# Two-layer diffusion backbone on 8 cores: a layer-norm's input ops issued per chunk behind the residual update, and its output ops issued per chunk behind the normalisation

## The chip, the cores and the metric

The kernel runs on the 8 cores of one Trainium2 chip, every core on its own tokens. The metric is the device time of one launch in microseconds (us), taken from the slowest core.

## The reference, cut to what matters

Two token groups pass through two layers. Each layer is a mixer (layer 0 attention, layer 1 a Conformer convolution) followed by a squared-ReLU MLP. Both are wrapped the same way, with D = 1024 features:

```
def modulate(x, shift, scale):
    return x * (1 + scale) + shift

def post_norm_update(x, sub_out, gate, g, b):
    return layer_norm(DN_ALPHA * x + gate * sub_out, g, b)

yp = post_norm_update(yp, op, g1p, ln1_g[i], ln1_b[i])
yp = post_norm_update(yp, sq_relu_mlp(modulate(yp, sh2p, sc2p), *mw), g2p, ln2_g[i], ln2_b[i])
```

The same lines follow for the sample tokens. So between any two sub-layers stand a residual update, a layer norm over the features and a modulation.

## The kernel before, in words

Activations lie feature-major: 1024 features are 8 chunks of 128 partitions, the tokens run along the free dimension. `R` holds the residual stream in f32, `H` the modulated bf16 input of the next sub-layer. Each core runs the program twice (`run_phase`): phase 0 for 1024 prompt tokens, in two tiles of 512; phase 1 for 1056 sample tokens, in three tiles of 352 until the convolution and in two tiles of 512 behind it.

The program is written as one list of operations per engine. `op` appends an operation to its engine's list and works out the semaphore waits from byte ranges; every engine runs its list strictly in program order. DMAs of weights go out on GpSimd's queue (POOL): four ring slots are refilled when `release` (line 349) is called, behind the last reader of the slot.

A sub-layer ends like this. `linear` (line 451) computes 8 output blocks m of a tile, 8 matmuls each; the "mm" pool has 4 PSUM banks, so TensorE can be at most 4 blocks ahead of whoever empties them. `accum` (line 461) empties a block with one VectorE (DVE) SCALAR_TENSOR_TENSOR into R. `layer_norm` (line 468) squares and copies the 8 chunks to bf16 on ScalarE (ACT), sums them over the features with 16 ones-matmuls, derives MEAN and RSTD with short DVE and ACT operations, and applies them with two DVE TENSOR_TENSOR per chunk (subtract the mean, multiply by RSTD). `prep` (line 439) then computes H from R with one ACT Identity per chunk and rescales R in place with one DVE TENSOR_SCALAR per chunk. The rescaling of a chunk overwrites what the Identity of that chunk reads, so it carries a wait on ACT.

`fin` (line 890) is `layer_norm` followed by `prep`. It is called at three places of each phase: behind attention's output projection "wo" (lines 896 to 901), at the end of layer 0's MLP through `on_done` (`mlp`, line 502), and behind the convolution's output projection "pw2" (lines 945 to 950). At "wo" and "pw2" the loop calls the fin of a tile only after the linear of the next tile. Inside the MLP, `stage2` calls it directly behind the tile's last block. `final` (line 953) is the layer norm behind layer 1's MLP, with no prep.

Of the kernel before, what the change touches and what calls it, by code (L numbers as in the profile page):

```python
# [5 lines left out]
F32 = mybir.dt.float32  # L6
BF16 = mybir.dt.bfloat16
# [250 lines left out]
def build_program():  # L258
# [177 lines left out]
    def cf(sub, cond, k, c):  # L436
        return COEF.ap[:, sub, cond, k, c:c + 1]

    def prep(sub, cond, a0, tw, src=None):
        for c in range(8):  # L440
            sv_ = R.v(c, a0, tw) if src is None else src.v(c, 0, tw)
            op("act", lambda h, c=c, sv_=sv_: h.activation(H.ap[:, c, a0:a0 + tw], sv_.ap, AF.Identity,
                                                           bias=cf(sub, cond, 1, c), scale=cf(sub, cond, 0, c)),
               reads=[sv_, COEF], writes=[H.v(c, a0, tw)])
        for c in range(8):
            sv_ = R.v(c, a0, tw) if src is None else src.v(c, 0, tw)
            op("dve", lambda h, c=c, sv_=sv_: h.tensor_scalar(R.ap[:, c, a0:a0 + tw], sv_.ap,
                                                              cf(sub, cond, 2, c), cf(sub, cond, 3, c), ALU.mult, ALU.add),
               reads=[sv_, COEF], writes=[R.v(c, a0, tw)])
# [8 lines left out]
                    reads=[slot, act.v(kc, a0, tw)], writes=[ps], inc=(kc == nk - 1))  # L458
            evac(m, ps)

    def accum(sub, cond, a0, tw):
        def ev(m, ps):
            op("dve", lambda h: h.scalar_tensor_tensor(R.ap[:, m, a0:a0 + tw], ps.ap, cf(sub, cond, 4, m), R.ap[:, m, a0:a0 + tw],
                                                       ALU.mult, ALU.add),
               reads=[ps, COEF, R.v(m, a0, tw)], writes=[R.v(m, a0, tw)])
        return ev

    def layer_norm(src, a0, tw, tmp_at, dst=None, copy_eng="act"):
        dst = src if dst is None else dst
        ZB = S.alloc([8, tw], BF16, at=tmp_at)  # L470
        ZQ = S.alloc([8, tw], BF16, at=tmp_at + 8 * tw * 2)
        MEAN = S.alloc([tw], F32, at=tmp_at + 16 * tw * 2)
        RSTD = S.alloc([tw], F32, at=tmp_at + 16 * tw * 2 + tw * 4)
        for c in range(8):
            op("act", lambda h, c=c: h.activation(ZQ.ap[:, c, :], src.ap[:, c, a0:a0 + tw], AF.Square),
               reads=[src.v(c, a0, tw)], writes=[ZQ.v(c, 0, tw)])
            if copy_eng == "act":
                op("act", lambda h, c=c: h.activation(ZB.ap[:, c, :], src.ap[:, c, a0:a0 + tw], AF.Copy),
                   reads=[src.v(c, a0, tw)], writes=[ZB.v(c, 0, tw)])
            else:  # L480
                op("pool", lambda h, c=c: h.tensor_copy(ZB.ap[:, c, :], src.ap[:, c, a0:a0 + tw]),
                   reads=[src.v(c, a0, tw)], writes=[ZB.v(c, 0, tw)])
        p1, p2 = bank("st", tw), bank("st", tw)
        for c in range(8):
            op("pe", lambda h, c=c: h.matmul(p1.ap, ONES.ap, ZB.ap[:, c, :], start=(c == 0), stop=(c == 7)),
               reads=[ONES, ZB.v(c, 0, tw)], writes=[p1], inc=(c == 7))
        for c in range(8):
            op("pe", lambda h, c=c: h.matmul(p2.ap, ONES.ap, ZQ.ap[:, c, :], start=(c == 0), stop=(c == 7)),
               reads=[ONES, ZQ.v(c, 0, tw)], writes=[p2], inc=(c == 7))
        op("dve", lambda h: h.tensor_scalar(MEAN.ap, p1.ap, 1.0 / D, None, ALU.mult), reads=[p1], writes=[MEAN])  # L490
        op("act", lambda h: h.activation(RSTD.ap, p1.ap, AF.Square, scale=1.0 / D), reads=[p1], writes=[RSTD])
        op("dve", lambda h: h.scalar_tensor_tensor(RSTD.ap, p2.ap, 1.0 / D, RSTD.ap, ALU.mult, ALU.subtract),
           reads=[p2, RSTD], writes=[RSTD])
        op("act", lambda h: h.activation(RSTD.ap, RSTD.ap, AF.Ln, bias=EPSC.ap[:, 0:1]), reads=[RSTD, EPSC], writes=[RSTD])
        op("act", lambda h: h.activation(RSTD.ap, RSTD.ap, AF.Exp, scale=-0.5), reads=[RSTD], writes=[RSTD])
        for c in range(8):
            op("dve", lambda h, c=c: h.tensor_tensor(dst.ap[:, c, a0:a0 + tw], src.ap[:, c, a0:a0 + tw], MEAN.ap, ALU.subtract),
               reads=[src.v(c, a0, tw), MEAN], writes=[dst.v(c, a0, tw)])
            op("dve", lambda h, c=c: h.tensor_tensor(dst.ap[:, c, a0:a0 + tw], dst.ap[:, c, a0:a0 + tw], RSTD.ap, ALU.mult),
               reads=[dst.v(c, a0, tw), RSTD], writes=[dst.v(c, a0, tw)])  # L500

    def mlp(l, sub, cond, tiles, on_done=None, stage_hook=None):
        HID = [S.alloc([8, 512], BF16, at=XBASE + i * 8192) for i in range(2)]
        HT = [S.alloc([512], F32, at=XBASE + 36864 + i * 2048) for i in range(3)]
        ht_rr = [0]
        work = [(f, t) for f in range(4) for t in tiles]
        slots = {}

        def stage1(i):
            f, (a0, tw) = work[i]  # L510
            if stage_hook is not None:
                stage_hook(i)
            if f not in slots:
                slots[f] = (need(f"w1_{l}_{f}"), need(f"w2_{l}_{f}"))
            hid = HID[i % 2]

            def ev(m, ps):
                ht = HT[ht_rr[0] % 3]
                ht_rr[0] += 1
                op("act", lambda h: h.activation(ht.ap[:, 0:tw], ps.ap, AF.Relu, bias=vcol(f"b1_{l}", f * 8 + m)),  # L520
                   reads=[ps, VEC], writes=[ht])
                op("dve", lambda h: h.scalar_tensor_tensor(hid.ap[:, m, 0:tw], ps.ap, vcol(f"b1_{l}", f * 8 + m), ht.ap[:, 0:tw],
                                                           ALU.add, ALU.mult),
                   reads=[ps, VEC, ht], writes=[hid.v(m, 0, tw)])
            linear(slots[f][0], 0, 8, H, a0, tw, ev)
            if i + 1 == len(work) or work[i + 1][0] != f:
                release(slots[f][0])

        def stage2(i):
            f, (a0, tw) = work[i]  # L530
            hid = HID[i % 2]
            ev = accum(sub, cond, a0, tw)
            for m in range(8):
                ps = bank("mm", tw)
                for kc in range(8):
                    op("pe", lambda h, ps=ps, m=m, kc=kc: h.matmul(
                        ps.ap, slots[f][1].ap[:, kc, m * 128:(m + 1) * 128], hid.ap[:, kc, 0:tw], start=(kc == 0), stop=(kc == 7)),
                        reads=[slots[f][1], hid.v(kc, 0, tw)], writes=[ps], inc=(kc == 7))
                ev(m, ps)
            if i + 1 == len(work) or work[i + 1][0] != f:  # L540
                release(slots[f][1])
            if f == 3 and on_done is not None:
                on_done(work[i][1])

        for i in range(len(work)):
            stage1(i)
            if i > 0:
                stage2(i - 1)
        stage2(len(work) - 1)
# [214 lines left out]
    def run_phase(ph):  # L764
        cond = ph
# [122 lines left out]
                    attn_core(B, j, qcol, nqw, qcol, kts)  # L888
        attn_flush()
        def fin(sub_next, t):  # L890
            layer_norm(R, t[0], t[1], LN_TMP)
            prep(sub_next, cond, t[0], t[1])

        coef(1, cond, 0, 3, 4, 5, "ln1_g0", "ln1_b0", "b2_0")
        so = need("wo")
        for i, (a0, tw) in enumerate(tiles):
            linear(so, 0, 8, H, a0, tw, accum(0, cond, a0, tw))
            if i > 0:
                fin(1, tiles[i - 1])
        release(so)  # L900
        fin(1, tiles[-1])
        def coefs_l1():
            coef(2, cond, 1, 0, 1, 2, "ln2_g0", "ln2_b0", "pw2_b")
            coef(3, cond, 1, 3, 4, 5, "ln1_g1", "ln1_b1", "b2_1")
# [38 lines left out]
                dma("sp", XSTAGE[ti].ap, xS[:, :, ti * 352:(ti + 1) * 352], writes=[XSTAGE[ti]])  # L943
        sp2 = need("pw2")
        for i, (a0, tw) in enumerate(own_tiles):
            linear(sp2, 0, 8, H, a0, tw, accum(2, cond, a0, tw))
            if i > 0:
                fin(3, own_tiles[i - 1])
        release(sp2)
        fin(3, own_tiles[-1])  # L950
        yout = yP if ph == 0 else yS

        def final(t):
            a0, tw = t
            layer_norm(R, a0, tw, LN_TMP)
            for c in range(8):
                op("act", lambda h, c=c: h.activation(R.ap[:, c, a0:a0 + tw], R.ap[:, c, a0:a0 + tw], AF.Identity,
                                                      bias=vcol("ln2_b1", c), scale=vcol("ln2_g1", c)),
                   reads=[R.v(c, a0, tw), VEC], writes=[R.v(c, a0, tw)])
            dma("sp", yout[:, :, a0 - own0:a0 - own0 + tw], R.ap[:, :, a0:a0 + tw], reads=R.vs(a0, tw))  # L960
# [126 lines left out]
```

How the kernel before makes its waits and increments, by code:

```python
                def body(h):  # L218
                    for waits, fn, inc in e.ops:
                        for sem, val in waits:
                            h.wait_ge(sem, val)
                        if fn is not None:
                            ins = fn(h)
                            if inc is not None:
                                ins.then_inc(inc[0], inc[1])
```

## Time and profile before

| | |
|---|---|
| median of 2 runs | 2461.07 us (2460.87 to 2461.28) |
| profiled execution | 2453.48 us, span of its slowest core (core 7) 2451.9 us |
| spans of the 8 cores | 2439.4 to 2451.9 us |
| busy share of the span | PE 76%, DVE 44%, ACT 39%, POOL 9% |

Almost every instruction is recorded at line 59, the helper through which `op` passes, so that lines tell nothing apart; instructions are told apart by engine, operation, shape and time. A row of the timeline merges neighbouring equal instructions: start, duration from the first start to the last end, engine, operation, output and input (partitions x elements), count, and in brackets the idle time before it on its engine with what ended it. Busy times of ACT and DVE instructions overlap at their edges when they follow each other closely.

### The profile page before, as it was taken

What the parts mean: (1) busy time and instruction counts of PE and PEld (TensorE: products, weight loads), DVE (VectorE), ACT (ScalarE), POOL (GpSimd) and SP (SyncE); (2) the same over time, 40 slices, a digit from 0 to 9 for tenths busy, and PEclk for the clock granted to TensorE, in tenths of its full rate; (3) what the DMA queues carried; (4) which work ended last, traced back from release to release, by engine and by line L of the source; (5) the groups of instructions that cost most, each with busy time, mean ns of one, the idle gap of its engine ahead of it and who ended that gap; (6) DMA issues with size and microseconds to landing.
All of it is one profiled execution on the core that took longest, in us unless ns stands there. A gap on an engine that the chain in (4) does not pass through costs nothing.

```text
span 2451.9 us, 34450 instructions; the slowest of 8 cores (2439.4 to 2451.9 us)
## 1 busy us (share of the span) xinstructions
PE 1868.0 (76%) x10872; PEld 964.8 (39%) x10872; DVE 1082.8 (44%) x2108; ACT 958.7 (39%) x1746; POOL 218.9 (9%) x316
## 2 busy tenths in 40 slices
PE   0475679897799559997497666679985997659995
PEld 0232234443377224443364222356653543214442
DVE  1234554346433554445432222654456234564445
ACT  0356441115244752115402666532244245652225
POOL 1000000000000100000234333000000001000000
PEclk9875779999899679999697565789997999769997
DMA  9677368864030011344305200114322110013401
GB/s 178 111 136 130 47 69 109 123 103 77 1 70 25 24 35 35 69 72 104 104 1 90 49 1 1 35 20 84 71 46 59 32 39 1 1 35 58 80 1 69
DMA packets 41086, 146.75 MB, mean 60 GB/s; under 512 B 3344, under 2 KB 20880, under 8 KB 27408
## 3 DMA queue, kind: packets, MB, share of 16 engines
q0 software_dynamic: 30608, 121.51, 29.6%
q1 hardware_dynamic: 10304, 23.04, 3.0%
q8 instruction: 95, 1.56, 0.3%
q14 instruction: 79, 0.65, 0.1%
HBM read 255.56 MB, written 10.49 MB: 109 GB/s over the span
## 4 chain that ended last, share of the span: by engine, by line
PE 65%; DVE 12%; ACT 8%; issue 5%; DMA 4%; another core or an unknown queue 3%; POOL 2%; DVEq 0%; ACTq 0%; SPq 0%; POOLq 0%
PE psarena L59 65%; DVE arena L59 12%; ACT arena L59 7%; DMA arena<-W 3%; POOL arena L59 2%; ACT L59 1%; DMA arena<-xH 0%; DVEq L221 0%; DMA yP<-arena 0%; POOL arena L204 0%; ACTq L221 0%; DMA arena<-cT 0%; SPq L204 0%; POOLq L221 0%
## 5 line engine op out<-in xcount | busy, mean ns | idle before, releaser
L59 PE MATMUL psarena<-arena 128*128 128x512 bf16 (+5 forms) x10872 | 1868.0, 334 | 561.8 <-ACT arena L59 279.0
L59 PEld LDWEIGHTS psarena<-arena 128*128 128x128 bf16 (+1 forms) x10872 | 964.8, 101 | 1464.5 <-issue 778.1
L59 DVE SCALAR_TENSOR_TENSOR arena<-psarena,arena 128x512 f32<-128x512 f32 (+5 forms) x730 | 488.4, 677 | 649.5 <-PE psarena L59 374.0
L59 ACT ACTIVATE arena<-arena 128x512 bf16<-128x512 f32 (+9 forms) x1062 | 559.1, 557 | 428.5 <-DVE arena L59 189.4
L59 ACT ACTIVATE arena<-psarena,arena 128x512 f32<-128x512 f32 (+1 forms) x328 | 207.9, 637 | 735.1 <-PE psarena L59 546.3
L59 ACT ACTIVATE arena<-psarena 128x512 bf16<-128x512 f32 (+5 forms) x334 | 164.9, 531 | 302.2 <-PE psarena L59 219.2
L59 DVE TENSOR_TENSOR arena<-psarena,arena 64x256 bf16<-64x256 f32 (+5 forms) x304 | 146.9, 484 | 296.3 <-ACT arena L59 203.0
L59 DVE TENSOR_TENSOR arena<-arena 128x512 f32<-128x512 f32 (+3 forms) x440 | 228.8, 554 | 59.4 <-ACT arena L59 37.5
L204 POOL DMA_DIRECT2D arena<-W x118 | 67.9, 584 | 1596.4 <-PE psarena L59 1595.0
L59 DVE TENSOR_SCALAR arena<-arena 128x128 bf16<-128x128 f32 (+4 forms) x422 | 136.0, 359 | 155.1 <-PE psarena L59 100.6
L59 POOL TENSOR_TENSOR arena<-arena 128x512 bf16<-128x512 bf16 (+3 forms) x124 | 116.2, 951 | 220.0 <-ACT arena L59 132.3
L59 DVE TENSOR_SCALAR arena<-psarena,arena 128x2 f32<-128x2 f32 (+2 forms) x144 | 45.6, 335 | 112.5 <-PE psarena L59 103.7
L59 POOL CAST arena<-arena 128x256 bf16<-128x256 f32 x64 | 27.6, 467 | 253.5 <-DVE arena L59 232.1
L59 ACT ACT_TABLE_LOAD x22 | 28.2, 1283 | 19.0 <-DVE arena L59 15.0
L59 DVE TENSOR_SCALAR arena<-psarena 128x512 f32<-128x512 f32 (+2 forms) x26 | 14.8, 569 | 44.3 <-PE psarena L59 44.3
L59 DVE COPY arena<-psarena 64x512 f32<-64x512 f32 (+1 forms) x16 | 8.8, 554 | 35.4 <-ACT arena L59 35.4
L59 DVE MEMSET arena<- 128x8 f32 (+4 forms) x8 | 15.3, 1908 | 5.2 <-issue 3.6
L59 POOL MEMSET arena<- 128x2048 bf16 (+2 forms) x3 | 5.2, 1719 | 25.6 <-ACT arena L59 21.4
L59 DVE COPY arena<-arena 128x8 f32<-128x8 f32 x12 | 4.0, 334 | 1.4 <-DVE arena L59 0.3
L59 DVE SCALAR_TENSOR_TENSOR arena<-arena 128x8 f32<-128x8 f32 x6 | 1.0, 168 | 0.8 <-DVE arena L59 0.3
L204 POOL DMA_DIRECT2D arena<-vctx x1 | 0.9, 892 | 0.1
L204 POOL DMA_DIRECT2D arena<-masks x1 | 0.7, 672 | 0.9 <-POOLq L259 0.9
(5 smaller groups left out, 0.9 us busy)
## 6 DMA issues: line engine op xcount, KB each, us to landing
arena<-W POOLq DMA_DIRECT2D x114, 1024.0 KB, 13.2
arena<-xS SPq DMA_DIRECT2D x3, 1408.0 KB, 6.7
arena<-xP SPq DMA_DIRECT2D x2, 2048.0 KB, 84.3
yP<-arena SPq DMA_DIRECT2D x2, 2048.0 KB, 9.2
yS<-arena SPq DMA_DIRECT2D x2, 2048.0 KB, 7.2
arena<-xH SPq DMA_DIRECT2D x1, 2048.0 KB, 11.8
arena<-rope SPq DMA_DIRECT2D x1, 1536.0 KB, 16.6
arena<-W POOLq DMA_DIRECT2D x4, 256.0 KB, 28.1
```

The costliest lines, as they stand in the source:

```text
L59: return lambda h: getattr(h, name)(*a, **k)
L204: e.ops.append((waits, lambda h: h.dma_start(out=out, in_=in_), (slot.sem, 16)))
```

## The change

`accum` gets `ln_pre`: behind the DVE update of block m it issues the square and the copy of chunk m (`ln_pre_chunk`), and `layer_norm` leaves them out (`pre_done`). `layer_norm` gets `post(c)`, called behind the two DVE operations of chunk c; `fin` passes `prep_chunk`, which issues the Identity and the rescaling of that chunk there. At "wo" and "pw2" the fin of a tile is called directly behind its own linear. `conv_post` keeps the old order, and `final` has no `post`.

```diff
+    def prep_chunk(sub, cond, a0, tw, c):
+        sv_ = R.v(c, a0, tw)
+        op("act", lambda h: h.activation(H.ap[:, c, a0:a0 + tw], sv_.ap, AF.Identity,
+                                         bias=cf(sub, cond, 1, c), scale=cf(sub, cond, 0, c)),
+           reads=[sv_, COEF], writes=[H.v(c, a0, tw)])
+        op("dve", lambda h: h.tensor_scalar(R.ap[:, c, a0:a0 + tw], sv_.ap, cf(sub, cond, 2, c), cf(sub, cond, 3, c), ALU.mult, ALU.add),
+           reads=[sv_, COEF], writes=[R.v(c, a0, tw)])
...
+    def ln_pre_chunk(src, c, a0, tw, tmp_at, copy_eng="act"):
+        ZB, ZQ, _, _ = ln_tmps(tw, tmp_at)
+        op("act", lambda h: h.activation(ZQ.ap[:, c, :], src.ap[:, c, a0:a0 + tw], AF.Square),
+           reads=[src.v(c, a0, tw)], writes=[ZQ.v(c, 0, tw)])
+        if copy_eng == "act":
+            op("act", lambda h: h.activation(ZB.ap[:, c, :], src.ap[:, c, a0:a0 + tw], AF.Copy),
+               reads=[src.v(c, a0, tw)], writes=[ZB.v(c, 0, tw)])
...
+    def accum(sub, cond, a0, tw, ln_pre=False):
         def ev(m, ps):
             op("dve", lambda h: h.scalar_tensor_tensor(R.ap[:, m, a0:a0 + tw], ps.ap, cf(sub, cond, 4, m), R.ap[:, m, a0:a0 + tw],
                                                        ALU.mult, ALU.add),
                reads=[ps, COEF, R.v(m, a0, tw)], writes=[R.v(m, a0, tw)])
+            if ln_pre:
+                ln_pre_chunk(R, m, a0, tw, LN_TMP)
         return ev
...
+        if not pre_done:
+            for c in range(8):
+                ln_pre_chunk(src, c, a0, tw, tmp_at, copy_eng)
...
                reads=[dst.v(c, a0, tw), RSTD], writes=[dst.v(c, a0, tw)])
+            if post is not None:
+                post(c)
...
-            ev = accum(sub, cond, a0, tw)
+            ev = accum(sub, cond, a0, tw, ln_pre=(f == 3))
...
         def fin(sub_next, t):
-            layer_norm(R, t[0], t[1], LN_TMP)
-            prep(sub_next, cond, t[0], t[1])
+            layer_norm(R, t[0], t[1], LN_TMP, pre_done=True, post=lambda c: prep_chunk(sub_next, cond, t[0], t[1], c))
...
-            linear(so, 0, 8, H, a0, tw, accum(0, cond, a0, tw))
-            if i > 0:
-                fin(1, tiles[i - 1])
-        release(so)
-        fin(1, tiles[-1])
+            linear(so, 0, 8, H, a0, tw, accum(0, cond, a0, tw, ln_pre=True))
+            if i == len(tiles) - 1:
+                release(so)
+            fin(1, tiles[i])
...
-            layer_norm(R, a0, tw, LN_TMP)
+            layer_norm(R, a0, tw, LN_TMP, pre_done=True)
```

The "pw2" loop is changed as the "wo" loop. Three places show how the instructions move.

DVE at "wo" of phase 0. The x16 are the residual updates of both tiles, the two rows behind them the mean and the variance, the x16 TENSOR_TENSOR the normalisation of a tile, the x8 TENSOR_SCALAR its rescaling. Before:

```order
L59 SCALAR_TENSOR_TENSOR arena<-psarena,arena 128x512 x16
L59 TENSOR_SCALAR arena<-psarena 128x512
L59 SCALAR_TENSOR_TENSOR arena<-psarena,arena 128x512
L59 TENSOR_TENSOR arena<-arena 128x512 x16
L59 TENSOR_SCALAR arena<-arena 128x512 x8
```

With the change the second tile's updates stand behind the first tile's fin, and each chunk's rescaling stands between its normalisation and that of the next chunk (the pair of rows comes 8 times a tile):

```order
L59 SCALAR_TENSOR_TENSOR arena<-psarena,arena 128x512 x8
L59 TENSOR_SCALAR arena<-psarena 128x512
L59 SCALAR_TENSOR_TENSOR arena<-psarena,arena 128x512
L59 TENSOR_TENSOR arena<-arena 128x512 x2
L59 TENSOR_SCALAR arena<-arena 128x512
...
L59 SCALAR_TENSOR_TENSOR arena<-psarena,arena 128x512 x8
```

DVE in a fin at the end of layer 0's MLP in phase 0, with what each instruction waits for (a wait on "dve" is on an earlier instruction of its own engine). Before, the last normalisation, the rescalings and the next tile's updates:

```order
L59 TENSOR_TENSOR arena<-arena 128x512
L59 TENSOR_TENSOR arena<-arena 128x512 [waits dve]
L59 TENSOR_SCALAR arena<-arena 128x512 [waits act] x7
L59 TENSOR_SCALAR arena<-arena 128x512 [waits dve,act]
L59 SCALAR_TENSOR_TENSOR arena<-psarena,arena 128x512 [waits pe] x8
```

With the change, two chunks:

```order
L59 TENSOR_TENSOR arena<-arena 128x512
L59 TENSOR_TENSOR arena<-arena 128x512 [waits dve]
L59 TENSOR_SCALAR arena<-arena 128x512 [waits dve,act]
L59 TENSOR_TENSOR arena<-arena 128x512
L59 TENSOR_TENSOR arena<-arena 128x512 [waits dve]
L59 TENSOR_SCALAR arena<-arena 128x512 [waits dve,act]
```

The wait of a rescaling on ACT stood behind all normalisations; now it stands ahead of the next chunk's.

PE at "wo" of phase 0, one piece of the difference. The x8 rows that wait for ACT are the 16 ones-matmuls of a tile; the pairs of rows with a wait on DVE are output blocks of the second tile's linear:

```order
-L59 MATMUL psarena<-arena 128x512 [waits dve]
-L59 MATMUL psarena<-arena 128x512 x7
 L59 MATMUL psarena<-arena 128x512 [waits act] x8
 L59 MATMUL psarena<-arena 128x512 x8
-L59 MATMUL psarena<-arena 128x512 [waits dve,act]
-L59 MATMUL psarena<-arena 128x512 [waits act] x7
```

The first tile's ones-matmuls now stand ahead of the second tile's linear, not behind it. ACT's list keeps its order; some of its waits are on other values.

## Rows read from the trace of the kernel before

**Rows 1.** The page: busy time of each engine; the chain that ended last.

```profile
PE 1868.0 (76%) x10872; PEld 964.8 (39%) x10872; DVE 1082.8 (44%) x2108; ACT 958.7 (39%) x1746; POOL 218.9 (9%) x316
...
PE 65%; DVE 12%; ACT 8%; issue 5%; DMA 4%; another core or an unknown queue 3%; POOL 2%; DVEq 0%; ACTq 0%; SPq 0%; POOLq 0%
```

**Rows 2.** Windows, core 7: stretch, length, busy us of PE, PEld, DVE, ACT, POOL; clock; DMA.

```profile
275.73:336.53 60.80, 31.98 (x128) 12.73 (x127) 38.34 (x63) 28.41 (x45) 3.68 (x5) 0.77 0.72 87
569.36:632.02 62.66, 33.45 (x136) 13.54 (x135) 45.87 (x65) 29.77 (x45) 1.05 (x2) 0.79 0.17 34
862.57:924.15 61.58, 31.48 (x128) 12.64 (x127) 38.34 (x63) 29.69 (x46) 1.07 (x2) 0.74 0.18 35
1538.94:1611.65 72.71, 37.38 (x208) 21.47 (x206) 48.16 (x113) 35.92 (x72) 1.12 (x2) 0.75 0.15 30
1809.67:1893.45 83.78, 48.25 (x280) 28.50 (x278) 56.75 (x106) 42.41 (x80) 2.11 (x4) 0.79 0.26 51
2132.51:2193.99 61.48, 31.39 (x128) 12.60 (x127) 38.32 (x63) 29.68 (x46) 1.07 (x2) 0.74 0.18 35
```

**Rows 3.** Timeline of "wo" in phase 0: last update, RSTD, first fin.

```profile
289.54 0.75 DVE L59 SCALAR_TENSOR_TENSOR arena<-psarena,arena 128x512 f32<-128x512 f32 x1 [0.97 <-PE psarena L59]
...
293.86 1.44 ACT L59 ACTIVATE arena<-arena 128x512 f32<-128x512 f32 x2 [1.21 <-DVE arena L59]
295.40 10.49 DVE L59 TENSOR_TENSOR arena<-arena 128x512 f32<-128x512 f32 x15 [1.04 <-ACT arena L59]
296.19 0.81 ACT L59 ACTIVATE arena<-arena 128x512 bf16<-128x512 f32 x1 [0.89 <-DVE arena L59]
...
305.81 3.74 DVE L59 TENSOR_SCALAR arena<-arena 128x512 f32<-128x512 f32 x8
```

**Rows 4.** Timeline of the MLP's end in phase 0: both tiles' fins.

```profile
570.20 1.15 ACT L59 ACTIVATE arena<-arena 128x512 bf16<-128x512 f32 x2 [0.58 <-DVE arena L59]
...
576.11 8.29 DVE L59 TENSOR_TENSOR arena<-arena 128x512 f32<-128x512 f32 x12 [1.04 <-ACT arena L59]
...
590.51 2.72 DVE L59 SCALAR_TENSOR_TENSOR arena<-psarena,arena 128x512 f32<-128x512 f32 x4
...
591.40 10.46 PE L59 MATMUL psarena<-arena 128*128 128x512 bf16 x39 [10.90 <-DVE arena L59]
...
607.22 10.49 DVE L59 TENSOR_TENSOR arena<-arena 128x512 f32<-128x512 f32 x15 [1.04 <-ACT arena L59]
```

**Rows 5.** Timeline of "pw2" in phase 0: ACT's table load.

```profile
880.68 1.28 ACT L59 ACT_TABLE_LOAD   x1 [1.13 <-DVE arena L59]
```

**Rows 6.** Timeline of the MLP's end in phase 1: fins of 352 tokens.

```profile
1814.95 7.98 DVE L59 TENSOR_TENSOR arena<-arena 128x352 f32<-128x352 f32 x15 [0.94 <-ACT arena L59]
1815.57 0.68 ACT L59 ACTIVATE arena<-arena 128x352 bf16<-128x352 f32 x1 [0.72 <-DVE arena L59]
...
1822.85 3.07 DVE L59 TENSOR_SCALAR arena<-arena 128x352 f32<-128x352 f32 x8
...
1860.15 8.35 PE L59 MATMUL psarena<-arena 128*128 128x352 bf16 x39 [8.91 <-DVE arena L59]
...
1872.85 7.98 DVE L59 TENSOR_TENSOR arena<-arena 128x352 f32<-128x352 f32 x15 [0.94 <-ACT arena L59]
```

**Rows 7.** Timeline of "wo" in phase 1: third fin, first MLP evacuations.

```profile
1595.56 7.99 DVE L59 TENSOR_TENSOR arena<-arena 128x352 f32<-128x352 f32 x15 [0.94 <-ACT arena L59]
...
1610.92 2.06 DVE L59 SCALAR_TENSOR_TENSOR arena<-psarena,arena 128x352 bf16<-128x352 f32 x4
```

**Rows 8.** Groups by shape: ACT in 70 to 110 us, DVE in 305.8 to 310.

```profile
L59 ACT ACTIVATE arena<-arena 128x512 bf16<-128x512 f32 x16 | 11.5, 800 | 84.7 <-DMA arena<-xP 84.7
...
L59 DVE TENSOR_SCALAR arena<-arena 128x512 f32<-128x512 f32 x8 | 3.7, 540 | 0.0
```

**Rows 9.** PE's waits for weights, 340 to 520 us; a window behind "wo" (columns of Rows 2).

```profile
PE psarena L59 <- DMA arena<-W: 8.2, 2, 6.5
...
334.00:376.00 42.00, 38.15 (x217) 17.68 (x218) 19.55 (x34) 9.64 (x15) 2.84 (x4) 0.90 0.43 58
```

More of the change, by code:

```diff
@@ L459, in linear, with ln_tmps @@
             evac(m, ps)
-    def accum(sub, cond, a0, tw):
+    def ln_tmps(tw, tmp_at):
+        ZB = S.alloc([8, tw], BF16, at=tmp_at)
+        ZQ = S.alloc([8, tw], BF16, at=tmp_at + 8 * tw * 2)
+        MEAN = S.alloc([tw], F32, at=tmp_at + 16 * tw * 2)
+        RSTD = S.alloc([tw], F32, at=tmp_at + 16 * tw * 2 + tw * 4)
+        return ZB, ZQ, MEAN, RSTD
+    def ln_pre_chunk(src, c, a0, tw, tmp_at, copy_eng="act"):
[5 more added lines that the diff above has]
+               reads=[src.v(c, a0, tw)], writes=[ZB.v(c, 0, tw)])
+        else:
+            op("pool", lambda h: h.tensor_copy(ZB.ap[:, c, :], src.ap[:, c, a0:a0 + tw]),
+               reads=[src.v(c, a0, tw)], writes=[ZB.v(c, 0, tw)])
+    def accum(sub, cond, a0, tw, ln_pre=False):
         def ev(m, ps):
@@ L465, in ev, with layer_norm @@
                reads=[ps, COEF, R.v(m, a0, tw)], writes=[R.v(m, a0, tw)])
+            if ln_pre:
+                ln_pre_chunk(R, m, a0, tw, LN_TMP)
         return ev
-    def layer_norm(src, a0, tw, tmp_at, dst=None, copy_eng="act"):
+    def layer_norm(src, a0, tw, tmp_at, dst=None, copy_eng="act", pre_done=False, post=None):
         dst = src if dst is None else dst
[L470 to L482, printed above, removed]
+        ZB, ZQ, MEAN, RSTD = ln_tmps(tw, tmp_at)
+        if not pre_done:
+            for c in range(8):
+                ln_pre_chunk(src, c, a0, tw, tmp_at, copy_eng)
         p1, p2 = bank("st", tw), bank("st", tw)
@@ L945, in run_phase @@
         for i, (a0, tw) in enumerate(own_tiles):
[L946 to L950, printed above, removed]
+            linear(sp2, 0, 8, H, a0, tw, accum(2, cond, a0, tw, ln_pre=True))
+            if i == len(own_tiles) - 1:
+                release(sp2)
+            fin(3, own_tiles[i])
         yout = yP if ph == 0 else yS
```

## The prediction, made before the changed kernel was run

> **What bounds the kernel now.** I read the page first, then the windows, then the timelines of the places that the change touches. On the page no engine is full: TensorE is busy 76% of the span and holds 65% of the chain that ended last, with 12% for DVE and 8% for ACT [rows 1]. TensorE sets the time in the long matmul stretches, where nothing is changed. The loss lies between sub-layers. Six stretches hold all the calls of fin [rows 2]: the first, third, fourth and sixth are "wo", "pw2", "wo" and "pw2", each from the start of tile 0's last residual update to where TensorE goes on with the fifth block of the next sub-layer; the second and fifth are the ends of layer 0's MLP in the two phases. Together they last 403 us, and TensorE is busy for 214 of them. The granted clock there is 0.74 to 0.79, since TensorE falls to the lower of its two levels (1.2 against 2.4 GHz) in the pauses and restarts slowly; I take whole stretches from the trace, so that this is inside them.
>
> In these stretches DVE is the engine that everybody waits for. At the MLP's end TensorE runs four blocks ahead, has no bank left and stands 10.90 us, until DVE is through with the fin and has emptied a bank [rows 4]. So the length of a fin on DVE is the price, and the question is what the change does to it.
>
> **What costs nothing.** The squares and copies are not moved in fact: ACT's list is in the same order as before, and the trace already has them paired behind each residual update (1.15 us for two, 0.58 us after the update [rows 4]). TensorE's blocks cover them, before and after; without that cover a tile would pay eight times 1.15 us.
>
> **Part 1: rescaling between the chunks.** Before, DVE runs one multiply and seven subtract-multiply pairs in 10.49 us, that is 1.40 us a pair, and then eight rescalings in 3.74 us [rows 3]. From the first multiply's start to the fin's end that is 305.81 + 3.74 - 295.40 = 14.15 us. ACT's Identity of chunk c runs beside DVE's next pair, and when the rescaling comes, its wait on ACT has long been met.
>
> With the change DVE meets that wait in every chunk, and the next chunk's pair is queued behind it. The Identity can't start before the chunk's multiply ends, and the rescaling overwrites what it reads. A period is then: 0.10 us from DVE to ACT (first multiply 0.69 us, ending 296.09; Identity at 296.19), the Identity 0.81, 0.10 back (RSTD ends 295.30, DVE goes on at 295.40 [rows 3]), a rescaling 0.46, and the next pair 1.40: 2.87 us. The Identity needs its 0.8 us beside an idle DVE too (800 ns, [rows 8]). The fin lasts 0.69 + 7 x 2.87 + (0.10 + 0.81 + 0.10 + 0.54) = 22.3 us against 14.15: **8.2 us more**. For 352 tokens, from [rows 6]: before 1822.85 + 3.07 - 1814.95 = 10.97 us; the period is 0.10 + 0.68 + 0.10 + 0.37 + 1.07 = 2.32 us, the fin 0.52 + 7 x 2.32 + 1.34 = 18.1 us: **7.1 us more**.
>
> The trace has no such alternation, so I bound the period. Below: ACT at the stride of its dense pairs, 1.15 / 2 = 0.575 instead of 0.81 [rows 4], 0.24 us less. Above: no overlap inside DVE, that is 0.54 [rows 8] + 0.10 + 0.69 + 0.10 + 0.69 instead of 0.46 + 1.40, 0.26 us more. I take 2.87, because the Identity alone is measured at both places and the lags are read at this very spot. Over the 14 fins on the path (8 of 512 tokens, 6 of 352) the bounds move the sum by 14 x 8 x 0.24 = 27 us down, or 14 x 7 x 0.26 = 25 us up.
>
> **Part 2: fin directly behind its linear.** At "wo" and "pw2" the fin of a tile is taken ahead of the next tile's residual updates on DVE, and its ones-matmuls ahead of the next linear on TensorE. What is queued behind it: the next tile's updates, for which TensorE's blocks wait. What is won: the next sub-layer finds H of tile 0 ready, and no longer waits through two fins in a row. The MLP's end has that very order now, so I copy its pieces. With 512 tokens: last update to first multiply 576.11 - 569.36 = 6.75 us [rows 2, 4]; fin; 0.8 us until TensorE gets a bank (586.86 + 3.74 = 590.60 is the fin's end, 591.40 the matmuls'); 607.22 - 591.40 = 15.8 us to the next first multiply [rows 4]; fin; 0.8 us. With 352 tokens the pieces are 5.28, 0.65 and 12.7 us [rows 2, 6].
>
> - "wo", phase 0: 6.75 + 22.3 + 0.8 + 15.8 + 22.3 + 0.8, and 0.2 for the MLP's first relu, queued on ACT behind the last Identity: 69.0 us against 60.8 [rows 2]: +8.2.
> - "pw2": the same and a table load of 1.28 us [rows 5]: 70.2 against 61.6 and 61.5 [rows 2]: +8.6 and +8.7.
> - "wo", phase 1, three tiles: 5.28 + 18.1 + 0.65, then 12.7 + 18.1 + 0.65, then 12.7 + 18.1 + 0.65 and 4.4 us for the coefficients that DVE computes there (1610.92 - 1595.56 - 10.97 [rows 7]): 91.3 against 72.7 [rows 2]: +18.6.
> - MLP's end, phase 0: only part 1, twice 8.2: +16.4. The clearing of the convolution's buffer and its first evacuations follow the second fin and shift with it.
> - MLP's end, phase 1: three times 7.1, and 0.2 as above: +21.5.
> - `final`, `conv_post` and all else: 0, their instructions stand as before.
>
> **The sum: +82 us.** Without part 1, with fins of 14.15 and 10.97 us, part 2 alone is worth 8.3 + 7.8 + 7.7 + 2.8 = 26.6 us of gain: it is good, and part 1 (8 x 8.2 + 6 x 7.1 = 108 us) eats it four times over.
>
> The ring's refill moves too: `release` waits for the last linear, which in phase 0 ends some 25 us later, while the MLP starts 8 us later, so these loads have 17 us less. TensorE waits for weights there for 8.2 us in all, and the DMA engines are busy only 0.43 of the 42 us in 334 to 376 [rows 9], 24 us free. I cost it at nothing; without that cover it is 17 us.
>
> The profiled execution took 2453.5 us and the median is 2461.1, 7.6 more; I add the difference to the median: **2543 us**.
>
> **Rivals.**
> - *The alternation is free* (ends on the other side). DVE's instructions and their busy time are unchanged; if the rescaling's wait cost nothing, only part 2 is left: 2461 - 27 = 2434 us, a little faster. It decides at a quarter of my price: 27 of 108 us, a wait of 0.25 us a chunk instead of 1.01. For it: DVE is busy 38 to 57 us of each stretch [rows 2], so idle time is there to be filled. Against: the Identity alone is 0.81 us, and nothing on DVE's list can pass the waiting rescaling. The Trainium skill ("VectorE: DVE Perf Modes", The DRAIN you can't avoid, and its rules for authors) says to minimise the number of DVE operations and not the semaphores, whose waits cost nothing extra between operations of one engine; read as a rule for this change it gives this rival's time. Here the wait is on another engine, and DVE stands 1.04 us before the first multiply for just such a one [rows 3]. Chance 0.05.
> - *Half the price*: ACT or DVE overlap more than the lower bound has it, fins grow by 4 us and not by 8: 54 - 27 = +27 us, 2488. For it: busy times overlap at their edges in dense rows. Against: a chain of dependent steps isn't dense. Chance 0.08.
> - *Weights late as well*: the refill of phase 0 comes 17 us too late: 2560 us. For it: the DMA engines are loaded behind "wo" (0.72 in the first stretch [rows 2]). Against: the free time above. Chance 0.09.
> - *It doesn't do what it says*: that the squares already overlap is counted; if the whole chain were hidden by something not seen, it is 2461. Chance 0.02.
>
> **How the numbers follow.** My forecast with its bounds, 2516 to 2568, has 0.76. The range takes it and the late weights: 2515 to 2572. About 2% is what a measurement can tell from no change, 49 us, so the line is at 2510. Slower by more: the forecast, the late weights and half of the half-price case, 0.89. Within 2%: the rest of that case, the free alternation and the unseen cover, 0.10. Faster by more: 0.01.
>
> **What would show it.** In the profile after, a fin's DVE rows should alternate: two TENSOR_TENSOR, an idle gap of about 1 us ended by ACT, one TENSOR_SCALAR, every 2.9 us (2.3 at 352 tokens), 112 times. TensorE's pause inside the MLP's end should grow from 10.9 to 19 us, a like pause should stand inside the second linear at "wo" and "pw2", and the ones-matmuls of the last tile should no longer come ACT-paced. Six stretches should be longer by about 8, 16, 9, 19, 22 and 9 us. I am wrong if DVE's gap is a quarter of a microsecond or less, or if the stretches grow by other sums than their fins; a shift between the stretches would point to the weights.

## The result and the profile after

The changed kernel takes **2550.91 us** in the median of 11 runs; the kernel before takes 2465.17 us in the median of 10 runs beside it and those shown ahead. The ratio is **1.0346, with a 95% interval of 1.0322 to 1.0371**: slower by 85 us of 2461. The forecast was 2543 us, from 2515 to 2572. A few executions (up to 2750.99 us here, and two of the four of the doubled Identity below, whose median of 2774.15 us is therefore not used) were disturbed and are left out of the ratios.

The profiled execution took 2552.65 us, its slowest core 2551.0 us against 2451.9 us: 99.1 us more. That is 14 more than by the ratio: the profiled execution of before stood 10.7 us below the mean of the runs that the ratio compares (2464.2 us), and this one stands 3.2 us above it (2549.5 us). The first rows are those of the page, to be read against [rows 1].

```profile
span 2551.0 us, 34580 instructions; the slowest of 8 cores (2527.3 to 2551.0 us)
...
PE 1860.9 (73%) x10872; PEld 964.1 (38%) x10872; DVE 1090.3 (43%) x2108; ACT 961.3 (38%) x1746; POOL 219.3 (9%) x316
...
PE 60%; DVE 14%; ACT 10%; issue 6%; DMA 4%; another core or an unknown queue 3%; POOL 2%; DVEq 0%; ACTq 0%; SPq 0%; POOLq 0%
...
L59 DVE TENSOR_SCALAR arena<-arena 128x128 bf16<-128x128 f32 (+4 forms) x422 | 144.5, 359 | 266.0 <-ACT arena L59 157.0
```

The counts of busy instructions are those of before (34580 instructions in all against 34450, but the 130 more are of kinds that are not counted as busy), and DVE is busy for only 8 us longer; on the chain TensorE's share falls by five points and those of DVE and ACT rise by two each. The last row is the group that contains the rescalings: the same 422 instructions now stand behind 266.0 us of idle time, most of it ended by ACT. Before, the page's row for the same group had 155.1 us, most of it ended by TensorE:

```profile
L59 DVE TENSOR_SCALAR arena<-arena 128x128 bf16<-128x128 f32 (+4 forms) x422 | 136.0, 359 | 155.1 <-PE psarena L59 100.6
```

The 111 us between them are close to what 64 chunks with a gap of 1.01 us and 48 with one of 0.88 us, as the timelines below show them, add up to: 107 us.

The timeline of "wo" in phase 0 shows where that idle time lies. Columns as in [rows 3].

```profile
277.41 0.75 DVE L59 SCALAR_TENSOR_TENSOR arena<-psarena,arena 128x512 f32<-128x512 f32 x1 [0.98 <-PE psarena L59]
...
284.16 0.69 DVE L59 TENSOR_TENSOR arena<-arena 128x512 f32<-128x512 f32 x1 [1.04 <-ACT arena L59]
284.95 0.81 ACT L59 ACTIVATE arena<-arena 128x512 bf16<-128x512 f32 x1 [0.89 <-DVE arena L59]
285.87 0.55 DVE L59 TENSOR_SCALAR arena<-arena 128x512 f32<-128x512 f32 x1 [1.02 <-ACT arena L59]
286.33 1.48 DVE L59 TENSOR_TENSOR arena<-arena 128x512 f32<-128x512 f32 x2
287.91 0.81 ACT L59 ACTIVATE arena<-arena 128x512 bf16<-128x512 f32 x1 [2.15 <-DVE arena L59]
288.83 0.55 DVE L59 TENSOR_SCALAR arena<-arena 128x512 f32<-128x512 f32 x1 [1.01 <-ACT arena L59]
...
306.58 0.55 DVE L59 TENSOR_SCALAR arena<-arena 128x512 f32<-128x512 f32 x1 [1.01 <-ACT arena L59]
307.04 2.72 DVE L59 SCALAR_TENSOR_TENSOR arena<-psarena,arena 128x512 f32<-128x512 f32 x4
...
307.93 10.48 PE L59 MATMUL psarena<-arena 128*128 128x512 bf16 x39 [19.38 <-DVE arena L59]
...
319.15 9.01 PE L59 MATMUL psarena<-arena 128*128 128x512 bf16 x41 [0.73 <-ACT arena L59]
...
347.99 3.57 PE L59 MATMUL psarena<-arena 128*128 128x512 bf16 x8 [19.84 <-DVE arena L59]
```

What was one block of 15 TENSOR_TENSOR and one of 8 TENSOR_SCALAR [rows 3] is now a sawtooth of three steps. DVE's pair ends at 287.81 and ACT starts 0.10 us later. ACT's Identity ends at 288.72, and DVE goes on 0.11 us later. From Identity to Identity it is 287.91 - 284.95 = 2.96 us. The fin lasts from 284.16 to 307.13, 22.97 us against 14.15. TensorE, four blocks into the second linear without a free bank, stands still for 19.38 us, until just behind the fin's end, and for 19.84 us in the second fin: that is the pause of the MLP's end [rows 4], now at "wo" as well and nearly twice as long. At the MLP's end itself it has become the same 19.38 us, against 10.90:

```profile
618.27 3.15 PE L59 MATMUL psarena<-arena 128*128 128x512 bf16 x7 [19.38 <-DVE arena L59]
```

For 352 tokens the timeline of phase 1 shows the same sawtooth, smaller:

```profile
1598.07 0.68 ACT L59 ACTIVATE arena<-arena 128x352 bf16<-128x352 f32 x1 [1.73 <-DVE arena L59]
1598.85 0.46 DVE L59 TENSOR_SCALAR arena<-arena 128x352 f32<-128x352 f32 x1 [0.88 <-ACT arena L59]
1599.23 1.15 DVE L59 TENSOR_TENSOR arena<-arena 128x352 f32<-128x352 f32 x2
1600.47 0.68 ACT L59 ACTIVATE arena<-arena 128x352 bf16<-128x352 f32 x1 [1.73 <-DVE arena L59]
```

The windows of the six stretches answer to [rows 2], each from the start of tile 0's last residual update to where TensorE goes on.

```profile
277.41:347.99 70.58, 29.90 (x128) 12.55 (x127) 39.47 (x63) 28.74 (x44) 3.69 (x5) 0.74 0.42 48
587.75:667.87 80.12, 33.61 (x137) 13.60 (x136) 47.29 (x65) 29.77 (x45) 1.05 (x2) 0.72 0.14 26
899.44:971.92 72.48, 30.53 (x129) 12.75 (x127) 39.47 (x63) 30.03 (x45) 1.06 (x2) 0.76 0.15 29
1589.75:1682.93 93.18, 35.39 (x208) 21.08 (x206) 49.91 (x113) 37.04 (x72) 1.12 (x2) 0.71 0.12 23
1881.08:1987.12 106.04, 47.15 (x280) 28.20 (x278) 58.96 (x106) 42.31 (x80) 2.11 (x4) 0.73 0.20 40
2222.15:2293.77 71.62, 29.67 (x128) 12.48 (x127) 39.48 (x63) 30.04 (x45) 1.07 (x2) 0.75 0.15 30
```

They grow from 403.0 to 494.0 us: **91 of the 99 us lie inside the six stretches**, and the busy times in them hardly change (DVE 39.47 against 38.34 us in the first). The other 8 us lie between them, as a sum of several differences of either sign; the largest, 6.9, is between the first and the second.

TensorE's waits over the whole run show the exchange that the change makes. First the changed kernel (in all, times, longest), then the kernel before:

```profile
PE psarena L59 <- DVE arena L59: 290.2, 58, 21.5
PE psarena L59 <- ACT arena L59: 238.2, 68, 39.0
```

```profile
PE psarena L59 <- ACT arena L59: 279.0, 92, 36.9
PE psarena L59 <- DVE arena L59: 147.4, 53, 12.4
```

The waits on ACT are 24 fewer and 40.8 us shorter (the ones-matmuls of the last tile no longer come at ACT's pace, as part 2 wanted: at 319.15 they follow each other behind one wait of 0.73 us); the waits on DVE have doubled, by 142.8 us.

### The profile page after: what moved, and what is told of

It is laid out like the page before. It is cut to its first block, busy times and chain, and to the rows that moved or that the text cites. A ratio compares the mean times of both kernels' runs of the same rounds, so it can differ in the third digit from the quotient of the medians.

```text
span 2551.0 us, 34580 instructions; the slowest of 8 cores (2527.3 to 2551.0 us)
## 1 busy us (share of the span) xinstructions
PE 1860.9 (73%) x10872; PEld 964.1 (38%) x10872; DVE 1090.3 (43%) x2108; ACT 961.3 (38%) x1746; POOL 219.3 (9%) x316
## 4 chain that ended last, share of the span: by engine, by line
PE 60%; DVE 14%; ACT 10%; issue 6%; DMA 4%; another core or an unknown queue 3%; POOL 2%; DVEq 0%; ACTq 0%; SPq 0%; POOLq 0%
PE psarena L59 60%; DVE arena L59 14%; ACT arena L59 9%; DMA arena<-W 3%; POOL arena L59 2%; ACT L59 1%; DVEq L221 0%; DMA arena<-xH 0%; DMA yP<-arena 0%; ACTq L221 0%; POOL arena L204 0%; DMA arena<-cT 0%; SPq L204 0%; POOLq L221 0%
## 5 line engine op out<-in xcount | busy, mean ns | idle before, releaser
L59 DVE TENSOR_TENSOR arena<-arena 128x512 f32<-128x512 f32 (+3 forms) x440 | 236.8, 554 | 59.7 <-ACT arena L59 37.5
L59 DVE TENSOR_SCALAR arena<-arena 128x128 bf16<-128x128 f32 (+4 forms) x422 | 144.5, 359 | 266.0 <-ACT arena L59 157.0
L59 DVE MEMSET arena<- 128x8 f32 (+4 forms) x8 | 15.3, 1908 | 5.2 <-ACT arena L59 3.6
```

The source lines that it names most:

```text
L59: return lambda h: getattr(h, name)(*a, **k)
```

## The experiments

The theory: the loss is DVE's wait for ACT in each of 112 chunks, and the new order of fins by itself is a gain. Rivals: the alternation of operations itself costs time, whatever is waited for; or the weights come late.

**e1: the new order without the per-chunk modulation.**

```diff
-            layer_norm(R, t[0], t[1], LN_TMP, pre_done=True, post=lambda c: prep_chunk(sub_next, cond, t[0], t[1], c))
+            layer_norm(R, t[0], t[1], LN_TMP, pre_done=True)
+            prep(sub_next, cond, t[0], t[1])
```

> Only part 2 of the change: the fin of a tile directly behind its linear, squares and copies issued per chunk, but the rescalings behind all normalisations as before. Theory (the wait of each rescaling on ACT is the whole loss): DVE's rows of a fin are 14.1 us again (11.0 at 352 tokens), the six stretches are shorter than before by 8, 0, 8, 3, 0 and 8 us, and the time is 10 to 27 us below the kernel before (27 by the stretches, less what weights that are asked for later take back in phase 0). Rival (the order of the fins is the loss, since the next tile's updates stand behind the fin): not faster than the kernel before, 20 us or more above it.

Measured: 2432.02 us beside 2462.11, ratio 0.9867 (0.9808 to 0.9925), 30 us less by the medians and 33 by the ratio, a little more than the 10 to 27 expected. Its timeline at "wo" in phase 0 has the blocks of [rows 3] again, and the pause is back to about that of [rows 4]:

```profile
276.15 0.75 DVE L59 SCALAR_TENSOR_TENSOR arena<-psarena,arena 128x512 f32<-128x512 f32 x1 [0.97 <-PE psarena L59]
...
282.91 10.47 DVE L59 TENSOR_TENSOR arena<-arena 128x512 f32<-128x512 f32 x15 [1.04 <-ACT arena L59]
...
293.30 3.74 DVE L59 TENSOR_SCALAR arena<-arena 128x512 f32<-128x512 f32 x8
...
297.84 2.72 PE L59 MATMUL psarena<-arena 128*128 128x512 bf16 x6 [10.54 <-DVE arena L59]
...
329.61 5.57 PE L59 MATMUL psarena<-arena 128*128 128x512 bf16 x14 [10.54 <-DVE arena L59]
```

The stretch lasts 329.61 - 276.15 = 53.5 us, 7.3 less than before. All six stretches, taken as in [rows 2], last 376.5 us against 403.0: the order is worth 26.5 us in them, and it was priced at 26.6.

**e2: the per-chunk modulation without the new order.** It is the kernel before with `prep_chunk` and `post` as in the change, and

```diff
-            layer_norm(R, t[0], t[1], LN_TMP)
-            prep(sub_next, cond, t[0], t[1])
+            layer_norm(R, t[0], t[1], LN_TMP, post=lambda c: prep_chunk(sub_next, cond, t[0], t[1], c))
```

> Only part 1: the kernel before with the rescaling of a chunk behind its normalisation, all loops in their old order. Theory: every fin takes 23 us on DVE (18.3 at 352 tokens). At wo and pw2 the next tile's squares stand on ACT behind the last Identity, which comes 10.9 us later, and the last fin is 8.8 us longer, so some 20 us each for the three places with two tiles and 24 with three; at the MLP's ends 17.5 and 22.3 as in the changed kernel. Sum: 115 to 130 us above the kernel before, so slower than the changed kernel. Rival (most of the loss is in the order of the fins): less than 60 us above before.

Measured: 2581.46 us, ratio 1.0476 (1.0435 to 1.0516). By the ratios e1 is worth -33 us and e2 +117, together 84; the changed kernel, with both, has +85. Each of these is known to no better than 6 to 15 us, so that the sum comes within 1 us is partly luck. **The two parts add up, and the per-chunk modulation is the whole loss.** The sawtooth stands in its timeline of "wo" too (here the first fin's last chunk: the pair, then the rescaling with its gap), and the last tile's ones-matmuls still wait for ACT:

```profile
315.58 1.48 DVE L59 TENSOR_TENSOR arena<-arena 128x512 f32<-128x512 f32 x2
...
318.07 0.55 DVE L59 TENSOR_SCALAR arena<-arena 128x512 f32<-128x512 f32 x1 [1.02 <-ACT arena L59]
...
319.15 0.59 PE L59 MATMUL psarena<-arena 128*128 128x512 bf16 x1 [25.99 <-ACT arena L59]
```

**e3: per chunk, but the rescaling one chunk late.** The same operations alternate; the rescaling of chunk c stands behind the normalisation of chunk c + 1.

```diff
+        for d in ([c - 1] if c else []) + ([7] if c == 7 else []):
+            rescale_chunk(sub, cond, a0, tw, d)
...
```

> The changed kernel, with the rescaling of chunk c issued behind the normalisation of chunk c+1, so that DVE and ACT still alternate per chunk but ACT has a whole pair of time for its Identity. Theory: Identity and lags take 1.0 us, a pair 1.4, so the wait is met when the rescaling comes; the period falls from 2.96 to 1.9 us, the fin to 14 to 15 us, and the time is that of the run with the order alone, within 5 us, 10 to 27 us below the kernel before. Rival (interleaving two kinds of DVE instructions or handing over per chunk costs by itself): the time stays near the changed kernel, 60 us or more above before.

Measured: 2438.35 us, ratio 0.9897 (0.9857 to 0.9936): 6 us above e1, and by the medians 113 below the changed kernel. The timeline of its "wo":

```profile
287.98 0.54 DVE L59 TENSOR_SCALAR arena<-arena 128x512 f32<-128x512 f32 x1
288.16 0.81 ACT L59 ACTIVATE arena<-arena 128x512 bf16<-128x512 f32 x1 [0.58 <-DVE arena L59]
288.44 1.48 DVE L59 TENSOR_TENSOR arena<-arena 128x512 f32<-128x512 f32 x2
289.83 0.54 DVE L59 TENSOR_SCALAR arena<-arena 128x512 f32<-128x512 f32 x1
290.01 0.81 ACT L59 ACTIVATE arena<-arena 128x512 bf16<-128x512 f32 x1 [1.04 <-DVE arena L59]
...
300.20 0.55 DVE L59 TENSOR_SCALAR arena<-arena 128x512 f32<-128x512 f32 x1 [0.56 <-ACT arena L59]
```

The rescalings alternate with the pairs without a gap, and the period is 289.83 - 287.98 = 1.85 us instead of 2.96: rescaling and pair back to back. The Identity of a chunk (288.16 to 288.97) now runs beside DVE's pair. So alternating costs nothing that shows; waiting does. Only the last chunk still waits, 0.56 us in this fin: 14 such waits would be 8 us, about the 6 by which e3 lies above e1 (the intervals of the two overlap).

**e4: the price doubled.** The Identity is issued twice.

```diff
-        op("act", lambda h: h.activation(H.ap[:, c, a0:a0 + tw], sv_.ap, AF.Identity,
-                                         bias=cf(sub, cond, 1, c), scale=cf(sub, cond, 0, c)),
-           reads=[sv_, COEF], writes=[H.v(c, a0, tw)])
+        for _ in range(2):
+            op("act", lambda h: h.activation(H.ap[:, c, a0:a0 + tw], sv_.ap, AF.Identity,
+                                             bias=cf(sub, cond, 1, c), scale=cf(sub, cond, 0, c)),
+               reads=[sv_, COEF], writes=[H.v(c, a0, tw)])
```

> The changed kernel with each chunk's Identity issued twice (the second repeats the first, the result is the same). ACT is free in these stretches, so this only lengthens the wait of the rescaling. Theory: each chunk takes one Identity more, 0.9 us at 512 tokens and 0.77 at 352; 64 and 48 chunks give 85 to 100 us above the changed kernel, about 2640 us. Rival (ACT's time is hidden and the loss comes from DVE's own order): within 15 us of the changed kernel.

Measured: ratio 1.0741 (1.0676 to 1.0806), so 97 us more than the changed kernel by the ratios. The timeline of its "wo" (the Identities, then DVE's gap):

```profile
288.38 1.72 ACT L59 ACTIVATE arena<-arena 128x512 bf16<-128x512 f32 x2 [2.14 <-DVE arena L59]
290.20 0.55 DVE L59 TENSOR_SCALAR arena<-arena 128x512 f32<-128x512 f32 x1 [1.92 <-ACT arena L59]
...
292.24 0.81 ACT L59 ACTIVATE arena<-arena 128x512 bf16<-128x512 f32 x1 [2.14 <-DVE arena L59]
```

The gap grows from 1.01 to 1.92 us and the period to 292.24 - 288.38 = 3.86. ACT is busy 38% of the span in the changed kernel, and yet each 0.9 us more on it in a chunk comes out of the end time in nearly full size: 112 chunks at up to 0.90 are at most 101 us. It lies in the six stretches: together they last 591.4 us against 494.0.

**e5: the changed kernel with three weight loads earlier.** The first three loads of layer 1's modulation weights in phase 0 (`ada1_load`) are issued ahead of "wo" instead of behind it; the ring's refill stays where it is. This is to test late weights as the cause of the 6.9 us between the first two stretches.

```diff
+        if ph == 0:
+            abufs = ada1_bufs()
+            for hp in range(3):
+                ada1_load(abufs, hp)
...
-                    ada1_load(abufs, 2 * i)
-                    ada1_load(abufs, 2 * i + 1)
+                    for hp in (2 * i, 2 * i + 1):
+                        if hp > 2:
+                            ada1_load(abufs, hp)
```

> The changed kernel, with the first three loads of layer 1's modulation weights in phase 0 issued ahead of wo instead of behind its last linear; nothing else is moved. In the changed kernel these loads and the ring's refill go out 27 us later than before, and the stretch between wo and the MLP's end of phase 0 is 6.9 us longer (239.8 against 232.8 us), with TensorE waiting for weights for 13.3 us instead of 8.2. Theory that these 7 us are the late weights: TensorE's waits for weights there fall below 5 us, the stretch to 226 to 233 us, and the time is 7 to 13 us below the changed kernel. Rival (the 7 us are variation between cores and executions): the stretch stays at 237 us or more and the time within 4 us.

Measured: 2550.21 us, ratio 1.0346 (1.0319 to 1.0373): nothing gained, the theory fell. The time between the first two stretches is 239.2 us, against 239.8 in the changed kernel and 232.8 before. TensorE's waits for weights in 330 to 600 us (in all, times, longest), first of the changed kernel, then of e5, and e5's timeline: POOL's issue of loads, and the longest of these waits.

```profile
PE psarena L59 <- DMA arena<-W: 13.3, 2, 9.8
```

```profile
PE psarena L59 <- DMA arena<-W: 15.3, 2, 8.3
```

```profile
236.67 3.69 POOL L204 DMA_DIRECT2D arena<-W  x5 [27.48 <-PE psarena L59]
...
458.50 1.91 PE L59 MATMUL psarena<-arena 128*128 128x2 bf16 x34 [8.28 <-DMA arena<-W]
```

Five loads now go out in a row at 236.67 (the changed kernel issued two there), three of them some 80 us ahead of their old place. But TensorE waits no less than in the changed kernel, at 458.50 and later. The loads that went out earlier thus did not shorten these waits. On every core of the kernel before, the changed one and e5, the waits stand at matmuls of 128x2, those of the modulation, whose weights come through three buffers of their own; at no other matmul does TensorE wait for weights in that window, so not for the ring's. Read core by core, the waits in that window are 7.7, 0, 0, 7.5, 4.9, 0, 0 and 8.2 us in the kernel before, 0, 9.0, 1.0, 7.2, 5.6, 13.3, 5.4 and 10.6 in the changed one, and 10.3, 1.8, 9.1, 1.7, 9.5, 1.4, 15.3 and 8.6 in e5: in each neighbouring pair of cores (0 and 1, 2 and 3, and so on) one waits 4.9 to 9.0 us longer than the other, and which one changes. In each of these three executions the slowest core is the one that waits longest. What decides between the two was not tried and stays open.

**e6: e1 with the rescalings taken out of the fin.** The theory says that what lies on DVE between a tile's last update and the next free bank sets the end. So the rescalings, which only the next residual update needs, are put two at a time behind the evacuations of the fifth to eighth block of what follows (one per block in the convolution's first tile).

```diff
-        for c in range(8):
+        def rescale(c):
...
+        for c in range(8):
+            if defer:
+                late.append(lambda c=c: rescale(c))
+            else:
+                rescale(c)
...
+            if m >= 4:
+                run_late(2)
...
-            layer_norm(R, t[0], t[1], LN_TMP, pre_done=True, post=lambda c: prep_chunk(sub_next, cond, t[0], t[1], c))
+            layer_norm(R, t[0], t[1], LN_TMP, pre_done=True)
+            prep(sub_next, cond, t[0], t[1], defer=True)
```

> The run with the order alone, and each tile's eight rescalings taken out of the fin: they are issued two at a time behind the next blocks' evacuations (the fifth to the eighth), or one per block in the convolution's first tile. Theory (TensorE's pauses in these stretches are as long as the fin keeps DVE from the next evacuation): fins are 10.4 us (8.0 at 352 tokens), and the stretches fall by 5.6, 7.3, 5.6, 9, 7.5 and 5.6 us against the order alone (at the last fin of wo and pw2 ACT's last Identity and first relu then end last, so only 2 of 3.7 us come through there): about 40 us, 2390 us. Rival (the pauses are set by the chain through ACT, and the rescalings lay in its shadow): within 10 us of the order alone.

Measured: 2397.26 us beside 2460.32, ratio 0.9738 (0.9714 to 0.9762): 32 us below e1 by the ratios, 35 by the medians. Its timeline at "wo" in phase 0 has, on DVE, the first banks emptied right behind the pairs, then two rescalings between two updates; on TensorE, its return and a wait for weights:

```profile
294.20 2.72 DVE L59 SCALAR_TENSOR_TENSOR arena<-psarena,arena 128x512 f32<-128x512 f32 x4
...
299.44 1.00 DVE L59 TENSOR_SCALAR arena<-arena 128x512 f32<-128x512 f32 x2
301.03 0.75 DVE L59 SCALAR_TENSOR_TENSOR arena<-psarena,arena 128x512 f32<-128x512 f32 x1 [0.59 <-PE psarena L59]
```

```profile
295.09 10.79 PE L59 MATMUL psarena<-arena 128*128 128x512 bf16 x39 [6.90 <-DVE arena L59]
...
345.77 4.47 PE L59 MATMUL psarena<-arena 128*128 128x2 bf16 x40 [9.82 <-DMA arena<-W]
```

The pause is down from 10.54 to 6.90 us, by the 3.7 us of eight rescalings, and these now lie where DVE waited for TensorE anyway (it still waits 0.59 us at 301.03). A part is given back: right behind "wo" TensorE waits for weights, 9.82 us here on the slowest core and 2.7 to 9.8 us on six of the eight. On the slowest core it is 23.2 us in 320 to 620 us, against 14.1 on that of e1. (e1 has such waits behind "wo" as well, 2.6 to 6.6 us on five cores; the earlier loads were not tried with it.)

**e7: e6 with e5's early loads.** The edit is both diffs.

> The deferred rescalings and the early loads together. Theory: the gains add, since one shortens pauses on DVE and the other waits for weights between the stretches: 8 to 14 us below the run with deferred rescalings, about 2380 us. Rival (with a shorter wo the weights are as late as before): within 4 us of it.

Measured: **2391.3 us, ratio 0.9711 (0.9694 to 0.9728)**, 6 us below e6, between what the theory and its rival expected. The intervals of e6 and e7 overlap, so this last gain is not clear of the noise. The wait behind "wo" is gone on all eight cores, and the weights cost 7.9 us in that window on the slowest; first TensorE's row behind "wo", then its waits in 320 to 620 us:

```profile
335.90 14.29 PE L59 MATMUL psarena<-arena 128*128 128x2 bf16 x80 [0.70 <-DVE arena L59]
```

```profile
PE psarena L59 <- DMA arena<-W: 7.9, 2, 6.6
```

So the early loads take away a wait right behind "wo" where one stands, as in e6; in the changed kernel, whose "wo" ends later, no core has one, and so e5 had none to take away. This version is 2.9% faster than the kernel before, and the fastest of those measured.

## Why the prediction was right

The forecast's mechanism held: DVE waits about 1 us for ACT in every chunk, the fins set TensorE's pause, and the order alone is a gain that this loss overgrows. Its steps against the measurement, in us:

| step | predicted | measured |
|---|---|---|
| period of a chunk, 512 / 352 tokens | 2.87 / 2.32 | 2.96 / 2.41 |
| a fin, 512 / 352 tokens | 22.3 / 18.1 | 23.0 / 18.7 |
| part 1 alone | +108 | +117 (e2) |
| part 2 alone | -26.6 | -26.5 in the six stretches, -33 by the ratio, -30 by the medians (e1) |
| "wo", phase 0 | +8.2 | +9.8 |
| MLP's end, phase 0 | +16.4 | +17.5 |
| "pw2", phase 0 | +8.6 | +10.9 |
| "wo", phase 1 | +18.6 | +20.5 |
| MLP's end, phase 1 | +21.5 | +22.3 |
| "pw2", phase 1 | +8.7 | +10.1 |
| all six stretches | +82 | +91 |
| between them | 0 | +8 |

*The term that was mis-sized* is the next pair. I took 1.40 us for it, from a dense row of seven pairs [rows 3]. That is the stride from pair to pair, where the next pair starts before the last has ended. Here ACT waits for the pair's end, and from its first start to its last end a pair takes 1.48 (286.33 to 287.81). The remaining 0.01 is a lag of 0.11 us. With the measured fins, 8 x (22.97 - 14.15) + 6 x (18.72 - 10.97) is 117 us, 9 more than the 108, and 82 + 9 is the 91 measured: in the sum nothing else inside the stretches is left to explain, though single stretches lie up to 1.1 us off either way. The upper bound of the period, 0.26 us more, had this case in it.

*Part 1, the wait*: e3 takes the wait away and leaves the alternation, e4 doubles it; both came as the theory had it.

*The free alternation* fell: DVE's gap is 1.01 us (0.88 for 352 tokens), not a quarter of one. The rule that the prediction named for it (the Trainium skill, "VectorE: DVE Perf Modes", The DRAIN you can't avoid: a semaphore costs nothing extra between operations of one engine) isn't contradicted: in e3 the same operations with waits that are already met follow each other without a gap. What costs is that another engine's 0.81 us starts only when DVE begins to wait.

*Half the price* fell too: nothing in the chain overlaps but 0.09 us between the rescaling and the next pair, and that was in the period.

*The late weights*: costed at nothing, the 17 us of less room may have cost something, though little. The 8 us between the stretches are 1.7, 6.9, 1.0, 3.0, 0.1, -4.0 and -0.7 in their order. The waits of the slowest core rose from 8.2 [rows 9] to 13.3 us, which would account for 5.1 of the 6.9. But the slowest core is another one (5, not 7), cores differ by as much within each run, and earlier loads did not help. And the rival spoke of the ring's refill, while TensorE waits there for modulation weights alone. So I don't count this rival as shown, and where those 7 us come from stays open.

The forecast is 8 us short of the median, 2543 against 2550.91. From profile to profile it is 17 us short (82 against 99.1): 9 for the pair and 8 between the stretches. That the medians differ by less is luck: before's median lies 7.6 us above its profiled execution, the changed kernel's 1.7 us below.

## What to carry to other kernels

Two engines that work on the same chunk in turn are as slow as the sum of both and their hand-overs, unless the step that waits for the other engine's result is queued at least one chunk late. So before interleaving, look at what stands behind the waiting instruction on its engine, and count one full latency of the other engine per hand-over; one chunk's shift in the issue order (e3) was worth some 110 us here. And what only a later stage needs (e6's rescalings) belongs behind the point where a scarce buffer comes free, not ahead of it.

## What was not expected of the hardware

- A subtract-multiply pair of 128x512 in f32 takes DVE 1.48 us from its first start to its last end, but follows the pair before it by 1.40 us in a row of them (10.47 us for 15 operations, less the first of 0.69, over 7). The next operation starts 0.08 to 0.09 us before the one ahead has ended, as behind a rescaling (0.55 us, the pair 0.46 behind its start), and only where the wait was already met or none was needed: the hand-overs between DVE and ACT that were read began behind the end of the step ahead.
- A hand-over between DVE and ACT took 0.10 us one way and 0.10 to 0.11 the other wherever it was read, with 512 and 352 tokens, so that a round trip costs 0.2 us beside the other engine's work. A few were longer (in the second fin of "wo" DVE's gap was once 1.36 us instead of 1.01).
- In 330 to 600 us TensorE's waits for weights differ by 4.9 to 9.0 us between the two cores of each neighbouring pair, with the same program on both, in the executions of the kernel before, the changed one and e5.
